# A conv norm beside attention: its order on GpSimd, its weights, and the rounds of the conv products

## The chip, the cores and the metric

The kernel runs on one core of one Trainium2 chip, as one program. The metric is the device time of one execution in microseconds (us). Before the change the median of 3 runs is 2595.43 us (2593.82 to 2599.15).

The core has five engines that run side by side and meet only at semaphores: TensorE (PE, with its weight loads as PEld), VectorE (DVE), ScalarE (ACT), GpSimd (POOL) and SyncE (SP), which here issues the DMAs. Each engine works through its own list strictly in order, so an instruction that waits holds back everything behind it on that engine.

## The reference

The program is two layers of a decoder trunk over 1040 tokens (16 meta tokens and 1024 others) of width 1024. The change lies in the first layer's mixer, which has two halves that are concatenated and go through one output projection:

```python
a = a_val * jax.nn.sigmoid(a_gate)
a = jax.nn.silu(layer_norm(causal_depthwise_conv(a, conv_w, conv_b), ln_g, ln_b))
...
o = sparse_index_attention(q, k, v, qi, ki, wi, topk).reshape(bsz, length, ATT_WIDTH)
return jnp.concatenate([a, o], axis=-1) @ w_out
```

`a` has 512 channels and a conv of width 31 along the tokens. Its layer norm is over the 512 channels of a token: subtract the mean, multiply by 1/sqrt(variance + eps), then times `ln_g` plus `ln_b`, then silu. The attention half has 8 heads of width 64; each query sees at most 256 picked keys. After the projection come the residual, a norm, and a two-level mixture of experts. The second layer is a recurrent block and experts of its own.

## The kernel before

**Where it lies.** `attention_and_conv` (line 1033) is one block of the program. Attention and the conv half share it: attention sets the rhythm, and the conv half is put beside it. Ahead of it the values are projected; behind it comes `mix_out` (line 1590), the output projection. A block ends for all engines together.

**Attention in rounds.** There are 72 steps, `STEPS` (line 952): 8 heads times 9 blocks of queries, block 0 with 16 rows and blocks 1 to 8 with 128. Block b sees 16 + 128 b keys. Within a head the blocks come in the order 0, 8, 1, 7, 2, 6, 3, 5, 4. So the widths of the scores, in order, are 16, 1040, 144, 912, 272, 784, 400, 656 and 528. TensorE, ScalarE and VectorE each run a loop over rounds n. In round n TensorE makes the scores of step n+3 (L1220, L1221), turns the exponentials of step n+1 into the other layout (L1231), then makes the values of step n (L1242). VectorE adds the mask and takes the maximum of step n+3 (L1368), takes the low halves of step n+1 (L1380) and adds up outputs (L1390, L1392). ScalarE makes the exponentials of step n+2 (L1314) and the high halves of step n+1 (L1325). Turned blocks pass through a ring of three PSUM banks, `t_ps`; conv products, means and variances use the same ring, in the order that `ring_order` (line 993) lists. Every 18 steps a pair of heads gets its denominators, from the steps 17, 35, 53 and 71 on.

**The heads' halves.** Queries and keys of a head come from DRAM into one buffer, `raw`, and GpSimd splits them into high and low parts, four instructions per head (`split`, L1143 and L1146). The split of head h waits for its load and for all scores of head h-2, whose place it takes. SyncE loads head h only after the split of head h-1.

**The conv half.** The channels lie as 32 groups. One group is five products on TensorE (`taps`, L1194), taken out with a bias by ScalarE (`take_conv`, L1285). Three groups come ahead of the rounds and 29 in the rounds of `GROUP_ROUNDS` (line 979), two of every three, up to round 42. SyncE loads each group's weights through a ring of three; `HEAD_BEFORE_BAND` says ahead of which of these loads a head's load stands. Heads 2 to 5 stand there; heads 6 and 7 come after the last conv group. The 32 groups are four tiles of eight groups, 128 partitions by 1040 elements each.

**The norm.** `MEAN_IN` puts the mean's products (L1201) behind every eighth group. The rest has fixed rounds (line 985), counted from `CONV_STEPS` = 43. GpSimd subtracts the mean from four tiles (L1161) once head 6 is split, then splits two blocks of projection weights (L1585, L1587), then head 7. ScalarE squares tile t in round 48 + t (L1293) into one of two spare tiles. TensorE sums the squares in round 49 + t (L1208). The root is in round 55 (L1296), the reciprocal in 56 (L1430). VectorE multiplies tile t by it in round 57 + t (L1435). In round 59 + t ScalarE makes tanh of the weighted tile in eight pieces, one per group, as each group has its own weight and bias (L1305); GpSimd applies half the weight and half the bias to the tile itself, eight instructions (L1152); VectorE makes (tanh + 1) times the tile in round 61 + t (L1439). The last of these is in round 64.

**What follows.** When all four tiles are done, SyncE stores the conv rows in eight DMAs (L1128). In `mix_out` SyncE first waits until all eight have landed, then loads the rows back in four DMAs (L3065), then loads projection weights 4 to 7 (L1652). TensorE starts there with attention's part, weight blocks 0 to 3, which are in SBUF already; the conv part needs the rows and blocks 4 to 7.

**The block's entry.** VectorE fills the three banks of `t_ps` with zeros (L1442) and signals `ready`; TensorE's first conv products wait for it.

## Time and profile before

| | us |
|---|---|
| median of 3 runs | 2595.43 |
| the profiled execution | 2595.57 |
| its span | 2593.8 |
| TensorE busy in the span | 2414.4 |
| VectorE busy | 2021.2 |
| ScalarE busy | 1684.7 |
| GpSimd busy | 649.3 |
| attention and conv block, about | 388 to 630 |

The span reaches from the first to the last instruction; the time of the execution is a little longer. Busy times of engines overlap each other, so they don't add up to the span. A row of a timeline gives the start, the time taken, engine, line, operation, output and inputs, and in brackets how long the engine stood idle before and what it then waited for. A row with a count of more than one merges instructions that follow on each other, and its time is that of all.

### The profile page before, as it was taken

What the parts mean: (1) busy time and instruction counts of PE and PEld (TensorE: products, weight loads), DVE (VectorE), ACT (ScalarE), POOL (GpSimd) and SP (SyncE); (2) the same over time, 40 slices, a digit from 0 to 9 for tenths busy, and PEclk for the clock granted to TensorE, in tenths of its full rate; (3) what the DMA queues carried; (4) which work ended last, traced back from release to release, by engine and by line L of the source; (5) the groups of instructions that cost most, each with busy time, mean ns of one, the idle gap of its engine ahead of it and who ended that gap; (6) DMA issues with size and microseconds to landing.
All of it is one profiled execution on the core that took longest, in us unless ns stands there. A gap on an engine that the chain in (4) does not pass through costs nothing. (4 is left out here: it accounts for less than half of the span.)

```text
span 2593.8 us, 37575 instructions
## 1 busy us (share of the span) xinstructions
PE 2414.4 (93%) x12649; PEld 2075.1 (80%) x12649; DVE 2021.2 (78%) x2592; ACT 1684.7 (65%) x1814; POOL 649.3 (25%) x485
## 2 busy tenths in 40 slices
PE   8989999986988999999999599998979999999997
PEld 8969978875767888888888499997868888888785
DVE  3788876766888999998998543447779998998886
ACT  3369836666117888878887465663147878877775
POOL 0105814362002222221222412120012222222223
PEclk9999999997988999999999699999979999999998
DMA  5503354324339699989898511114359699999994
GB/s 173 140 1 98 82 98 127 105 66 127 108 118 372 231 352 371 369 342 331 291 369 309 189 49 41 41 33 149 98 195 355 239 351 368 375 370 366 374 369 183
DMA packets 121517, 565.80 MB, mean 218 GB/s; under 512 B 23735, under 2 KB 32183, under 8 KB 72144
## 3 DMA queue, kind: packets, MB, share of 16 engines
q1 hardware_dynamic: 96304, 513.25, 54.7%
q0 software_dynamic: 25120, 51.36, 7.2%
q8 instruction: 53, 0.87, 0.1%
q14 instruction: 40, 0.33, 0.0%
HBM read 575.32 MB, written 73.28 MB: 250 GB/s over the span
## 5 line engine op out<-in xcount | busy, mean ns | idle before, releaser
L2251 DVE TENSOR_TENSOR e0wlo<-e0raw,e0whi 128x2048 fp32r<-128x2048 f32 x214 | 486.9, 2289 | 60.3 <-ACT e0whi L2099 60.3
L2099 ACT ACTIVATE e0whi<-e0raw 128x2048 fp32r<-128x2048 f32 x214 | 409.8, 1915 | 91.0 <-PE e0banks L94 77.4
L2251 DVE TENSOR_TENSOR e1wlo<-e1raw,e1whi 128x2048 fp32r<-128x2048 f32 x138 | 313.1, 2288 | 42.4 <-ACT e1whi L2099 42.3
L2099 ACT ACTIVATE e1whi<-e1raw 128x2048 fp32r<-128x2048 f32 x138 | 263.9, 1913 | 40.2 <-PE e1banks L94 33.5
L92 PE MATMUL e0banks<-e0whi,e0xh 128*128 128x512 f32 x576 | 231.0, 401 | 3.7 <-DVE e0xl L2256 3.7
L94 PE MATMUL e0banks<-e0whi,e0xl 128*128 128x512 f32 x576 | 225.9, 392 | 0.0
L93 PE MATMUL e0banks<-e0wlo,e0xh 128*128 128x512 f32 x576 | 225.6, 392 | 0.0
L2251 DVE TENSOR_TENSOR e_wu<-e1raw,e_wu 128x2048 fp32r<-128x2048 f32 x70 | 160.3, 2292 | 18.2 <-ACT e_wu L2099 18.0
L92 PE MATMUL odd_banks<-h2T_hi,odd_w_hi 128*128 128x348 f32 x480 | 171.5, 357 | 0.8 <-DVE h2T_lo L2571 0.5
L2099 ACT ACTIVATE e_wu<-e1raw 128x2048 fp32r<-128x2048 f32 x70 | 134.3, 1918 | 48.7 <-PE e1banks L94 29.2
L93 PE MATMUL odd_banks<-h2T_lo,odd_w_hi 128*128 128x348 f32 x480 | 155.2, 323 | 0.0
L94 PE MATMUL odd_banks<-h2T_hi,odd_w_lo 128*128 128x348 f32 x480 | 154.9, 323 | 0.0
L92 PEld LDWEIGHTS e0banks<-e0whi,e0xh 128*128 128x128 f32 x576 | 108.5, 188 | 33.7 <-issue 11.3
L94 PEld LDWEIGHTS e0banks<-e0whi,e0xl 128*128 128x128 f32 x576 | 108.5, 188 | 23.2
L93 PEld LDWEIGHTS e0banks<-e0wlo,e0xh 128*128 128x128 f32 x576 | 108.7, 189 | 20.7
L92 PE MATMUL e1banks<-e1whi,e1xh 128*128 128x512 f32 x280 | 115.6, 413 | 5.7 <-DVE e1xl L2256 5.5
L2504 DVE TENSOR_TENSOR odd_w_lo<-odd_w_raw,odd_w_hi 128x1024 fp32r<-128x1024 f32 x18 | 22.3, 1240 | 119.5 <-ACT odd_w_hi L2500 119.5
L92 PE MATMUL e0banks<-e0whi,e0hh 128*128 128x512 f32 x280 | 112.1, 400 | 0.0
L94 PE MATMUL e1banks<-e1whi,e1xl 128*128 128x512 f32 x280 | 110.5, 395 | 0.0
L93 PE MATMUL e1banks<-e1wlo,e1xh 128*128 128x512 f32 x280 | 110.3, 394 | 0.0
L94 PE MATMUL e1banks<-e_wu,e1xl 128*128 128x512 f32 x280 | 109.2, 390 | 0.0
L93 PE MATMUL e0banks<-e0wlo,e0hh 128*128 128x512 f32 x280 | 109.1, 390 | 0.0
(515 smaller groups left out, 6880.7 us busy)
## 6 DMA issues: line engine op xcount, KB each, us to landing
e0raw<-in_moe_w_gate SPq DMA_DIRECT2D x72, 1024.0 KB
e0raw<-in_moe_w_up SPq DMA_DIRECT2D x72, 1024.0 KB
e0raw<-in_moe_w_down SPq DMA_DIRECT2D x72, 1024.0 KB
e1raw<-in_moe_w_gate SPq DMA_DIRECT2D x70, 1024.0 KB
e1raw<-in_moe_w_up SPq DMA_DIRECT2D x70, 1024.0 KB
e1raw<-in_moe_w_down SPq DMA_DIRECT2D x70, 1024.0 KB
qki_w_raw<-in_w_even SPq DMA_DIRECT2D x22, 512.0 KB, 5.7
pre<-in_conv_band SPq DMA_DIRECT2D x32, 320.0 KB, 2.9
```

The source lines that it names most:

```text
L92: pe.matmul(out, stat[0], mov[0], start=start, stop=False)
L93: pe.matmul(out, stat[0], mov[1], start=False, stop=False)
L94: return pe.matmul(out, stat[1], mov[0], start=False, stop=stop)
L2099: act.activation(w_hi[i], raw[:, i, :], ACT.Copy).then_inc(hi_done[i], 1)
L2251: dve.tensor_tensor(w_lo[i], raw[:, i, :], w_hi[i].bitcast(F32), ALU.subtract).then_inc(lo_done[i], 1)
L2504: eng.tensor_tensor(self.w_lo[:, n % 2, :], self.raw[:, n % 2, :], self.w_hi[:, n % 2, :].bitcast(F32), ALU.subtract).then_inc(self.lo_don ...
```

## The change

Six things change in `attention_and_conv` and the constants ahead of it.

1. The 29 conv groups go into five of eight rounds in place of two of three, and end in round 45 in place of 42. `CONV_STEPS` becomes 46 and all rounds counted from it move.
2. `HEAD_BEFORE_BAND` counts rounds in a way that no longer needs a conv group in the head's own round. Head 6's load then stands ahead of the weights of group 31; only head 7's comes after the last group.
3. GpSimd splits head 7 ahead of the four subtractions, and the two blocks of projection weights at the very end.
4. GpSimd multiplies each tile by half the norm's weight, one instruction per tile, once ScalarE has squared it. VectorE's scaling waits for that. GpSimd adds half the bias after the scaling, again one instruction per tile. ScalarE's tanh is one instruction per tile, with neither scale nor bias, and waits for that addition.
5. Rounds after the change: mean of the last tile 47, squares 51 to 54, variances 53 to 56, root 58, reciprocal 59, scaling 60 to 63, tanh 63 to 66, product 64 to 67.
6. The zero fill of the three banks and the semaphore `ready` are gone.

```diff
-GROUP_ROUNDS = [n for n in range(N) if n % 3 != 2][:CG - FIRST_GROUPS]
+GROUP_ROUNDS = [n for n in range(N) if n % 8 not in (2, 4, 7)][:CG - FIRST_GROUPS]
...
-HEAD_BEFORE_BAND = {GROUP_IN[n] + BAND_RING: h for h in range(2, HEADS) for n in (NB * (h - 1) - 6,) if GROUP_IN.get(n, CG) + BAND_RING < CG}
+HEAD_BEFORE_BAND = {sum(m < n for m in GROUP_ROUNDS) + FIRST_GROUPS + BAND_RING: h for h in range(2, HEADS) for n in (NB * (h - 1) - 6,) if sum(m < n for m in GROUP_ROUNDS) + FIRST_GROUPS + BAND_RING < CG}
...
-CENTRE_AT, VAR_AT, ROOT_AT, SCALE_AT, SWISH_AT, OUT_AT = (CONV_STEPS + n for n in (4, 6, 12, 14, 16, 18))
+SQUARE_AT, VAR_AT, ROOT_AT, SCALE_AT, SWISH_AT, OUT_AT = (CONV_STEPS + n for n in (5, 7, 12, 14, 17, 18))
...
+        def each(row, a):
+            return row[:, a:a + W4].rearrange("p (g n) -> p g n", n=1).broadcast_to([P, W4, NPH])
...
-            def line(g):
-                pool.wait_ge(turned_on, g + 1)
-                pool.tensor_scalar(group(g), group(g), half[:, g:g + 1], half[:, CG + g:CG + g + 1], ALU.mult, ALU.add
-                                   ).then_inc(lined, 1)
...
             for h in range(1, HEADS):
-                if h == HEADS - 1:
-                    pool.wait_ge(mean_done, CT)
-                    for t in range(CT):
-                        pool.tensor_tensor(tile(t), tile(t), every(mean), ALU.subtract).then_inc(cen_done, 1)
-                    ahead.split_all(pool, out_hi, out_lo)
                 for part in range(4):
                     split(h, part)
+            pool.wait_ge(mean_done, CT)
+            for t in range(CT):
+                pool.tensor_tensor(tile(t), tile(t), every(mean), ALU.subtract).then_inc(cen_done, 1)
             pool.wait_ge(halved, 1)
-            for g in range(CG):
-                line(g)
+            for t in range(CT):
+                pool.wait_ge(sq_done, t + 1)
+                pool.tensor_tensor(tile(t), tile(t), each(half, W4 * t), ALU.mult).then_inc(weighted, 1)
+            for t in range(CT):
+                pool.wait_ge(normed, t + 1)
+                pool.tensor_tensor(tile(t), tile(t), each(half, CG + W4 * t), ALU.add).then_inc(lined, 1)
+            ahead.split_all(pool, out_hi, out_lo)
             pool.wait_ge(out_lo, ahead.split)
...
             def beside(n):
-                t = n - CENTRE_AT - 1
+                t = n - SQUARE_AT
...
                 if 0 <= t < CT:
-                    act.wait_ge(normed, t + 1)
-                    act.wait_ge(halved, 1)
+                    act.wait_ge(lined, t + 1)
                     if t >= 2:
                         act.wait_ge(swished, t - 1)
-                    for i in range(W4):
-                        g = W4 * t + i
-                        act.activation(spare[:, t % 2, i, :], group(g), ACT.Tanh, bias=half[:, CG + g:CG + g + 1],
-                                       scale=half[:, g:g + 1]).then_inc(turned_on, 1)
+                    act.activation(spare[:, t % 2, :, :], tile(t), ACT.Tanh).then_inc(turned_on, 1)
...
-                    dve.wait_ge(cen_done, t + 1)
+                    dve.wait_ge(weighted, t + 1)
                     dve.tensor_tensor(tile(t), tile(t), every(mean), ALU.mult).then_inc(normed, 1)
...
-                    dve.wait_ge(lined, W4 * (t + 1))
+                    dve.wait_ge(turned_on, t + 1)
...
-            for i in range(T_RING):
-                ins = dve.memset(t_ps[i][:], 0.0)
-            ins.then_inc(ready, 1)
```

## Rows read from the trace of the kernel before

**Rows 1.** Windows: stretch and length, busy times of engines, granted clock, DMA share, GB/s.
```profile
400.00:540.00 140.00, 131.28 (x1011) 122.45 (x1011) 96.86 (x245) 88.67 (x233) 56.98 (x22) 0.99 0.41 113
...
550.00:554.00 4.00, 3.96 (x20) 3.88 (x20) 1.42 (x3) 3.24 (x7) 4.00 (x3) 0.59 0.56 125
...
578.40:587.63 9.23, 6.75 (x41) 5.81 (x39) 9.16 (x18) 6.40 (x16) 2.19 (x3) 0.82 0.23 92
...
587.63:620.02 32.39, 20.45 (x101) 17.29 (x101) 20.93 (x45) 23.50 (x61) 14.09 (x30) 0.74 0.16 28
```

**Rows 2.** Timeline of VectorE, score steps 44, 49, 52, 68 and 71.
```profile
523.29 0.70 DVE L1368 CUSTOM_DVE_ANT_0 sm<-s_ps,score 128x528 f32<-128x528 f32 x1
...
537.46 0.42 DVE L1368 CUSTOM_DVE_ANT_0 sm<-s_ps,score 128x272 f32<-128x272 f32 x1
...
544.24 0.84 DVE L1368 CUSTOM_DVE_ANT_0 sm<-s_ps,score 128x656 f32<-128x656 f32 x1
...
612.73 0.97 DVE L1368 CUSTOM_DVE_ANT_0 sm<-s_ps,score 128x784 f32<-128x784 f32 x1 [0.21 <-PE s_ps L1221]
...
620.02 0.70 DVE L1368 CUSTOM_DVE_ANT_0 sm<-s_ps,score 128x528 f32<-128x528 f32 x1
```

**Rows 3.** Timeline at the block's entry.
```profile
388.30 1.07 ACT L1336 ACTIVATE q_hi_lo<-pre 128x1044 fp32r<-128x1044 f32 x1 [1.38 <-PEq L124]
...
390.18 6.52 PE L1194 MATMUL t_ps<-glu,pre 128*128 128x130 f32 x30 [3.95 <-DVE t_ps L1442]
```

**Rows 4.** Timeline of GpSimd, first and last of head 7's four splitting instructions.
```profile
565.79 2.86 POOL L1143 TENSOR_SCALAR q_hi_lo<-pre 128x1044 fp32r<-128x1044 f32 x1
...
574.15 2.42 POOL L1146 TENSOR_TENSOR k_lo<-pre,k_hi 128x1044 fp32r<-128x1044 f32 x1
```

**Rows 5.** Timeline from round 42 to the first variance products.
```profile
526.33 0.87 ACT L1325 ACTIVATE pT<-t_ps 128x512 fp32r<-128x512 f32 x2 [0.98 <-PE t_ps L1231]
...
531.27 1.95 PE L1201 MATMUL t_ps<-glu,const 128*128 128x130 f32 x16
...
546.61 8.75 POOL L1161 TENSOR_TENSOR glu<-glu,conv_mean 128x1040 f32<-128x1040 f32 x4
...
548.91 1.07 ACT L1293 ACTIVATE conv_spare<-glu 128x1040 f32<-128x1040 f32 x1 [5.88 <-POOL glu L1161]
...
550.03 3.60 PE L1208 MATMUL t_ps<-conv_spare,const 128*128 128x130 f32 x16 [4.73 <-ACT conv_spare L1293]
```

**Rows 6.** Timeline of scaling, tanh, line and product.
```profile
580.35 1.22 DVE L1435 TENSOR_TENSOR glu<-glu,conv_mean 128x1040 f32<-128x1040 f32 x1
...
602.54 3.20 ACT L1305 ACTIVATE conv_spare<-glu,conv_half 128x130 f32<-128x130 f32 x8 [1.57 <-DVE glu L1439]
...
603.13 3.51 POOL L1152 TENSOR_SCALAR glu<-glu,conv_half 128x130 f32<-128x130 f32 x8 [2.60 <-ACT conv_spare L1305]
...
607.56 0.66 PE L1231 MATMUL t_ps<-const,pr 128*128 128x128 f32 x2 [4.04 <-DVE pT L1380]
```

**Rows 7.** GpSimd and VectorE at once: timeline, and one line's durations (min/median/max ns).
```profile
585.44 9.26 POOL L1152 TENSOR_SCALAR glu<-glu,conv_half 128x130 f32<-128x130 f32 x16 [8.87 <-ACT conv_spare L1305]
...
1754.79 3.37 POOL L2963 TENSOR_TENSOR gate<-rg_t,gate 128x1040 f32<-128x1040 f32 x1 [5.33 <-ACT gate L2844]
...
L2950 DVE TENSOR_TENSOR gate<-rg_t,gate x3: 504/506/2509, 1756.0 to 1758.9; 128x348 f32<-128x348 f32 x2, 128x344 f32<-128x344 f32 x1
```

**Rows 8.** Timeline of the tail; DMA rates in 40 slices from 605 to 665 us.
```profile
611.27 1.24 DVE L1439 SCALAR_TENSOR_TENSOR glu<-conv_spare,glu 128x1040 f32<-128x1040 f32 x1
...
612.54 12.23 SPq L1128 DMA_DIRECT2D conv_rows<-glu  x8
...
630.19 1.76 SPq L3065 DMA_DIRECT2D glu<-conv_rows  x4
...
646.92 0.40 PE L92 MATMUL m_y<-m_whi,m_xhi 128*16 128x512 f32 x1 [2.97 <-DVE m_xlo L1716]
...
GB/s 0 0 0 0 0 36 90 138 153 186 161 124 193 131 182 37 0 144 352 355 361 391 396 412 401 347 399 331 160 5 0 0 0 0 0 0 197 249 3 0
```

More of the change, by code:

```diff
@@ L1054, in attention_and_conv @@
         hi0_done, hi_done, lo_done = d.sem("qk_hi0"), d.sem("qk_hi"), d.sem("qk_lo")
[L1055 removed]
+        s_mm, s_read, exp_done, t_mm, p_hi_done, t_free, pv_mm, low_done, o_added, o_done, rden_one, rden_done = (
             d.sem(n) for n in ("s_mm", "s_read", "exp_done", "t_mm", "p_hi", "t_free", "pv_mm", "o_low", "o_added",
[L1057 removed]
+                               "o_done", "rden_one", "rden_done"))
         padded, conv_mm, conv_done = (d.sem(n) for n in ("pT_padded", "conv_mm", "conv_done"))
[L1059 to L1060 removed]
+        mu_mm, mean_done, cen_done, sq_done, var_mm, var_done, std_done, rstd_done, weighted, normed, halved, turned_on, lined, swished = (
+            d.sem(n) for n in ("mu_mm", "mean_done", "cen_done", "sq_done", "var_mm", "var_done", "std_done", "rstd_done", "weighted", "conv_normed",
                                "halved", "tanh_done", "lined", "swished"))
@@ L1175, in bank_free @@
                 i = nth_use[use] - T_RING
-                kind, k = uses[i] if i >= 0 else ("none", 0)
+                if i < 0:
+                    return
+                kind, k = uses[i]
                 if kind == "turned":
@@ L1182, in bank_free @@
                     pe.wait_ge(mean_done, k + 1)
-                elif kind == "var":
+                else:
                     pe.wait_ge(var_done, k + 1)
-                else:
-                    pe.wait_ge(ready, 1)
             def taps(g):
@@ L1338, in _ @@
             act.activation(warm[:], const[:, C_ONE:C_ONE + 1], ACT.Exp)
-            act.wait_ge(ready, 1)
             act.wait_ge(padded, 1)
```

4 lines of the change are left out of this document (removed).

## The prediction

> **What bounds the kernel now.** The chip's one profiled run took 2595.57 us, of which 2593.8 are the span; the rest, 1.8 us, lies around it. Only the attention block (388 to 630 us) and the start of the output projection behind it can move, so I read those stages alone, first in the table of engine busy times by stretch [rows 1]. From 400 to 540 us TensorE is busy 131.28 of 140 us: it is the bound, and moving its work about gains nothing. From 550 to 554 its granted clock is 0.59, behind a gap. From 578.4 to 587.6 VectorE is full (9.16 of 9.23). From 587.6 to 620.0 nobody is full, and that stretch is the largest loss. The timeline then says what each gap waits for.
>
> For the working I count rounds. VectorE's score step m (L1368) stands at the head of round m-3, and its width tells m, so these rows date the rounds [rows 2]: R41 (start of round 41) 523.29, R46 537.46, R49 544.24, R65 612.73, R68 620.02. The last two stretches of [rows 1] run from R57 (578.40) to R60 (587.63) and from there to R68. A round with nothing beside it takes 2.45 us: R65 to R68 is 7.29 for three.
>
> **The start of the block.** Three fills of PSUM banks and TensorE's wait for them go. TensorE now begins at 390.18 after an idle 3.95 us, while ScalarE is in the block from 388.30 [rows 3]. TensorE could start at 388.4. The first scores stand behind 6.52 us of conv products on it, by whose end head 0's halves are long made. So 1.8 us go, with bounds 0 (something else holds the engine at the block's entry) and 3.4 (a stretch at half clock less). Everything up to round 45 is then 1.8 early. Nothing else changes there: 29 groups are spread over 46 rounds, not 43, each still five products, and TensorE is full. The groups' bank waits may shift by 1 us either way.
>
> **The head loads and splits.** Head 6's load no longer waits for the last conv group, and its split comes some 15 us earlier; TensorE never waited for that split, so it counts nothing. Head 7's load stands behind the last group (round 45) and two weight loads; it lands before round 50. Its split also needs all scores of head 5, step 53, which TensorE makes at the head of round 50, just ahead of VectorE's score step (I take 0.4 us).
>
> **The centring.** This is the step that I expect to be worse. The order on GpSimd is now head 7's split, then the four subtractions. Before: subtractions from 546.61, ScalarE waits 5.88 for the first, TensorE 4.73 [rows 5]. After: R50 = 537.46 - 1.8 - 1.95 (the last mean's products, 531.27 to 533.22, leave rounds 44 to 45) + 6.78 (three rounds, R46 to R49) + 1.95 (that mean, now in round 47) + 2.5 = 544.9. The split starts at 544.5 and takes 10.8 (565.79 to 576.57), the first subtraction 2.2 [rows 4, 5], so the first centred tile is there at 557.5. ScalarE reaches its square in round 51 about 4 us after those scores (score step at 523.29 in round 41, last copies ahead of the same place in round 42 at 526.33 + 0.87 [rows 2, 5]), at 548.3. It waits 9.2 us, 3.3 more than now. Queued behind it are the exponentials of step 54 and the copies of step 53. TensorE has one more set of scores ahead of its stop than now (about 1), so its gap grows from 4.7 to 7.3: +2.6. The gap of 4.73 was followed by a stretch at half clock, 1.2 GHz (mean 0.59 from 550 to 554), in which 16 variance products took 3.60 against 1.95 for 16 mean products of the same shape at full clock, 2.4 GHz [rows 1, 5]. I take one such cost more after the longer gap, +1.7, between 0 and 3.4.
>
> **Variances, root and scaling.** The squares of the third and fourth tile now wait for variance products of their own round, not of the round before: ScalarE loses up to 2 us twice, but TensorE's next turn needs an exponential issued a round earlier. 0, at most +2. The broadcast weighting on GpSimd has no row here; between 2.2 (the subtraction of this shape) and 3.51 (the eight small lines of a tile) each [rows 5, 6], four of them are done by about round 58 and are needed at 60: 0. The root with its two table loads moves from round 55 to 58; what it costs leaves the rounds before R57 and comes back behind it, so it cancels. The three scalings leave rounds 57 to 59, where VectorE was full: 3 x 2.45 = 7.35 in place of 9.23. Sum: -1.9.
>
> **Tanh, bias and product.** Now each tile has eight tanh pieces (3.20 us on ScalarE), eight lines on GpSimd (3.51) and one product on VectorE, chained through two spare tiles: all engines wait in turn, TensorE up to 4.04 us [rows 6]. R60 to R68 is 32.39 us. After it ScalarE does one tanh per tile; bounded by the square of that shape (1.07 [rows 5]) and by 3.20, I take 1.07, because it is the same engine with the same 1040 elements. GpSimd's bias addition runs three rounds ahead of the tanh. Then VectorE bounds rounds 60 to 67: 20.93 us of work in that stretch now [rows 1], plus three more scalings (1.22 each [rows 6]) is 24.6, and at a fill of 0.98, a little under the 9.16 of 9.23 before, 25.2. That is -7.2. The lower bound is 8 x 2.45 = 19.6, which is TensorE's pace; the upper one 8 x 3.6.
>
> **GpSimd beside VectorE.** These rounds now have GpSimd at work nearly all the time: bias additions in 61 to 64, then four weight splits of 2.4 to 2.8 in 65 to 68. The trace shows what that does. VectorE's product of two SBUF tiles in the second layer takes 2.509 us for a piece whose like takes 0.504, while GpSimd's 3.37 us operation from 1754.79 runs [rows 7]. Sixteen of the small lines take 9.26 when two scalings fall into them, against 2 x 3.51 [rows 6, 7]. So either engine holds up the other for a whole instruction. A scaling then comes 0.3 us before GpSimd's addition ends, three times; a product of two tiles comes 0.3 to 0.9 before a split ends, four times (2.6 to 2.8 less the 1.9 us from one product's end to the next one's turn): +3.5, between 0 and 7 x 2.0. By the Trainium skill ("SBUF — State Buffer", section "Who interferes with whom") a VectorE instruction contends with a GpSimd one that reads SBUF only if both its inputs are in SBUF. The long product in the trace fits that, and by this rule the sum holds 3.5; on the view that the engines run independently it would hold 0 and the forecast would be 2595.6.
>
> R68 after: 620.02 - 1.8 + 2.6 + 1.7 - 1.9 - 7.2 + 3.5 = 616.9, a gain of 3.1.
>
> **The tail.** The gain does not reach the end. The conv rows are finished at the end of round 67, not 64: at 616.7, where it is 612.51 now (611.27 + 1.24). Their eight stores are issued over 12.23 us and their traffic ends at about 628.0 [rows 8], 15.5 after the first. The projection's SyncE queue first waits for those stores, then loads the conv rows, then weight blocks 4 to 7. Now that queue starts at 630.19, 2.2 us after the stores land, because attention ends later still. After, they land at 632.2, and the queue starts at 632.4: +2.2. ScalarE waits for those weights there already, and TensorE 2.97 us for the first conv product (at 646.92 [rows 8]), so this delay is on the path in full. TensorE's early pieces fill 13.5 us, from shortly after 630.2 to 643.95; after, it enters at about 629.3 (616.7 + 12.2 of issuing stores), is through at 643 and idles some 6 us, not 2.97. The 4.73 us gap before brought half clock, the 2.97 one did not, so I add 1.5, between 0 and 3.4. Total: +2.2 + 1.5 = +3.7, 2599.3 by the profiled run, and 2599.1 by the median of 2595.43, which lies 0.14 lower. What comes behind in the program is fenced by block ends and shifts with it.
>
> **Rivals.** (1) *Faster: the rounds behind 60 run free.* If GpSimd's operations fall between VectorE's products (-3.5) and a round there takes 2.6 (20.8 for eight, another -4.4), R68 is 609.0, the stores land at 624.3 and the queue starts near 624.5: -5.7, 2589.7 with the median as base. For it: ScalarE's load falls by 4 x (3.20 - 1.07) = 8.5 us, and full clock may hold. Against it: VectorE alone sums to 3.1 per round. (2) *Slower: the port decides.* If each of the four products waits the 2.0 us seen in [rows 7], not 0.3 to 0.9, R68 moves 5.4 later and all of it counts in the tail: 2604.5. It decides from the point where VectorE's turn falls into the first half of a split. For it: GpSimd has no gaps in those rounds. Against it: the two engines fall into step after the first wait. (3) *No change: neither port nor clock costs anything, the centring as computed.* The conv rows are then finished at 611.5, land at 627.0, and the queue starts at 627.2: -3.0, 2592.4; with one of the two clock costs, 2594 to 2596. The later conv rows have eaten the gain. (4) That head 7's split is early enough for no wait at the centring would take step 53's scores before round 47; the code puts them in round 50, so I give it nothing.
>
> **Numbers.** Forecast (2597 to 2602) 0.40; rival 1 0.24; rival 2 0.20; rival 3 0.16. The least difference that this measurement can tell is about 0.2%, 5.2 us. Faster by more: two thirds of rival 1 and a quarter of rival 3, 0.20. Slower by more: rival 2 and the upper third of the forecast, 0.34. Within: 0.46. The range, 2589.5 to 2606.0, takes in both outer rivals' centres and the bounds of the start and the clock.
>
> **What would show it.** The wait before the first square at 8 to 10 us; TensorE's gap there near 7 and half clock behind it; the eight rounds from 60 at 25 to 30 us in place of 32.39; single scalings and products of VectorE (1.2 now) at 1.5 to 3; the first conv store 3 to 5 us later than 612.54 and the queue's restart right behind its landing; TensorE idle 5 to 8 us before the first conv product of the projection. I am wrong if the first store comes before 611, or if the loads of weights start while stores are still in flight.

## The result, and the profile after

The changed kernel takes 2602.35 us (median of 14 runs, 2597.55 to 2606.79); the kernel before, on the same chip, takes 2596.69 us (14 runs, 2593.14 to 2602.72). The ratio is 1.0025, with a 95% interval from 1.0017 to 1.0032. So it is slower by a quarter of a per cent, some 6 us. The forecast was 2599.1 us, or +3.7. Its range held the time, but it gave "within 0.2%" the largest chance, and the ratio came out just beyond that; its interval starts a little below 0.2%, so the side of that line is not certain.

The profiled execution has a span of 2600.0 us, 6.2 more than before. Two executions start the block at different times for reasons ahead of it: ScalarE's first instruction in it is at 388.30 before [rows 3] and at 385.87 after. All dates below in the form "+n" are therefore counted from that instruction. The part behind the block differs between single executions too: from TensorE's first product into `m_rk`, in the work behind the projection (670.91 before, 674.39 after), to the end of the span are 1922.9 us before and 1925.6 after, and 1922.7 to 1928.6 over all twelve traces. So the 6.2 us of the span are 2.4 less ahead of the block, 5.9 more in it and 2.7 more behind it, and only the 5.9 is explained here. Before, round 46 begins at +149.2, round 49 at +155.9, round 50, behind TensorE's stop, at +165.9, round 68 at +231.7, and the first conv store is issued at +224.2 [rows 2, 8].

This is the timeline of the kernel after, all engines, in the form of the rows of before. The score steps of VectorE (L1364) again date the rounds: 16x16 stands at the head of round -3, 272 wide at that of round 46, and the two rows of 528 at those of rounds 50 and 68.

```profile
385.87 1.08 ACT L1333 ACTIVATE q_hi_lo<-pre 128x1044 fp32r<-128x1044 f32 x1 [1.38 <-PEq L124]
...
385.89 5.24 PE L1195 MATMUL t_ps<-glu,pre 128*128 128x130 f32 x30 [2.09 <-PEq L124]
...
391.21 0.16 DVE L1364 CUSTOM_DVE_ANT_0 sm<-s_ps,score 16x16 f32<-16x16 f32 x1 [1.71 <-PE s_ps L1222]
...
533.98 0.42 DVE L1364 CUSTOM_DVE_ANT_0 sm<-s_ps,score 128x272 f32<-128x272 f32 x1
...
543.91 0.71 DVE L1364 CUSTOM_DVE_ANT_0 sm<-s_ps,score 128x528 f32<-128x528 f32 x1
...
543.97 2.86 POOL L1146 TENSOR_SCALAR q_hi_lo<-pre 128x1044 fp32r<-128x1044 f32 x1 [13.88 <-PE s_ps L1222]
...
554.83 8.75 POOL L1160 TENSOR_TENSOR glu<-glu,conv_mean 128x1040 f32<-128x1040 f32 x4
...
557.14 1.07 ACT L1294 ACTIVATE conv_spare<-glu 128x1040 f32<-128x1040 f32 x1 [10.14 <-POOL glu L1160]
...
558.56 0.19 PE L1232 MATMUL t_ps<-const,pr 16*16 16x16 f32 x1 [8.41 <-ACT pr L1311]
...
564.52 1.08 ACT L1294 ACTIVATE conv_spare<-glu 128x1040 f32<-128x1040 f32 x1 [2.67 <-PE t_ps L1209]
...
569.54 1.08 ACT L1294 ACTIVATE conv_spare<-glu 128x1040 f32<-128x1040 f32 x1 [1.87 <-PE t_ps L1209]
...
582.19 1.28 ACT L1297 ACT_TABLE_LOAD   x1
...
586.10 0.87 PE L1232 MATMUL t_ps<-const,pr 128*128 128x128 f32 x6 [1.84 <-ACT pr L1311]
...
586.63 0.69 DVE L1376 TENSOR_TENSOR pT<-t_ps,pT 128x512 fp32r<-128x512 f32 x1 [2.90 <-ACT pT L1322]
...
604.32 3.77 POOL L1578 TENSOR_SCALAR out_hi<-pre 128x1024 fp32r<-128x1024 f32 x1
...
615.20 0.70 DVE L1364 CUSTOM_DVE_ANT_0 sm<-s_ps,score 128x528 f32<-128x528 f32 x1
...
615.31 12.21 SPq L1131 DMA_DIRECT2D conv_rows<-glu  x8
...
631.58 1.76 SPq L3058 DMA_DIRECT2D glu<-conv_rows  x4
...
648.00 0.61 PE L92 MATMUL m_y<-m_whi,m_xhi 128*16 128x512 f32 x1 [6.71 <-DVE m_xlo L1709]
...
663.54 0.50 PE L92 MATMUL m_y<-out_hi,m_xhi 128*128 128x512 f32 x1 [0.65 <-DVE m_xlo L1716]
```

Read it from the top. TensorE starts with ScalarE, where it stood idle 3.95 us before [rows 3], and the first score step comes at +5.3. Round 46 then begins at 533.98, which is +148.1, and round 50 at +158.0. GpSimd has just begun to split head 7 (543.97), so its four subtractions start at 554.83 only, and ScalarE, whose list has the first square next, stands for 10.14 us. TensorE lacks an exponential that is queued behind that square and stands for 8.41. Round 68 begins at +229.3, 2.4 sooner than before. But the conv rows' first store is at +229.4, 5.2 later than before, because the last product is now three rounds later. The stores must land before the queue goes on (631.58, +245.7), and TensorE stands 6.71 us, not 2.97 [rows 8], before its first conv product, at +262.1.

The windows of the kernel after, with the same columns as [rows 1]:

```profile
400.00:540.00 140.00, 128.05 (x990) 118.29 (x989) 96.09 (x241) 86.75 (x229) 60.52 (x23) 1.00 0.43 114
...
558.50:563.50 5.00, 3.62 (x17) 3.54 (x18) 3.66 (x9) 3.29 (x8) 5.00 (x3) 0.50 0.05 16
...
578.65:589.00 10.35, 7.28 (x53) 6.28 (x51) 6.95 (x16) 8.74 (x17) 0.00 (x0) 0.93 0.00 1
...
589.00:615.90 26.90, 19.73 (x114) 17.66 (x114) 25.79 (x49) 17.35 (x38) 20.30 (x8) 0.84 0.00 1
...
648.00:652.00 4.00, 4.00 (x10) 1.42 (x11) 1.14 (x2) 1.07 (x1) 0.00 (x0) 0.50 0.19 74
```

The first line is a surprise: TensorE is busy 128.05 us of 140, where it was 131.28 [rows 1]. The second and the last show the granted clock at 0.50, the lower of its two levels (1.2 GHz), right behind the stops of 8.41 and 6.71 us. The third is rounds 57 to 59, 10.35 us where 9.23 stood, and there VectorE is no longer full. The fourth is rounds 60 to 67 and a little more: VectorE is busy 25.79 of 26.90, so the eight rounds, 26.2 us where they were 32.39, now have VectorE as their bound.

The durations of one tile's operations by line (count: least/median/most in ns, then the stretch):

```profile
L1431 DVE TENSOR_TENSOR glu<-glu,conv_mean x4: 1218/1222/1645, 590.0 to 600.7; 128x1040 f32<-128x1040 f32 x4
...
L1167 POOL TENSOR_TENSOR glu<-glu,conv_half x4: 1919/1930/3169, 591.3 to 602.4; 128x1040 f32<-128x1040 f32 x4
...
L1435 DVE SCALAR_TENSOR_TENSOR glu<-conv_spare,glu x4: 1231/1346/1957, 603.5 to 614.0; 128x1040 f32<-128x1040 f32 x4
...
L1303 ACT ACTIVATE conv_spare<-glu x4: 1067/1074/1083, 598.5 to 608.9; 128x1040 f32<-128x1040 f32 x4
```

Here one scaling is 0.42 us over its shortest and the four products exceed theirs by 0.96 in sum: VectorE pays about 1.4 us for GpSimd beside it. GpSimd pays too: one bias addition takes 3.169 in place of 1.93, and the first halves of the weight split 3.77 and 3.76 (604.32 in the timeline above) where they take 2.78 and 2.77 in the kernel before.

So the time went to four places: the rounds up to 46, which gave back most of what the sooner start and the moved mean had won; the root, which did not cancel; the later stores; and half clock behind a longer stop. In "+" dates the first conv product is 3.5 us late, and the last row of the timeline, the first product of the next block of tokens, is 5.9 late (+277.7 against 660.08 - 388.30 = +271.8).

### The profile page after: what moved, and what is told of

Read it like the earlier page. It is cut to its first block and busy times, and to the rows that moved or that the text cites. A ratio compares the mean times of both kernels' runs of the same rounds, so it can differ in the third digit from the quotient of the medians.

```text
span 2600.0 us, 37515 instructions
## 1 busy us (share of the span) xinstructions
PE 2407.2 (93%) x12649; PEld 2066.5 (79%) x12649; DVE 2023.1 (78%) x2589; ACT 1676.0 (64%) x1786; POOL 652.0 (25%) x461
```

## The experiments

Each kernel was profiled once and timed beside the kernel before on the same chip; ratios are to that kernel. A trace shows one execution, which need not be a typical one, so what the traces say is set beside the timed runs each time.

**The start alone.** The kernel before without the zero fill:

```diff
-            for i in range(T_RING):
-                ins = dve.memset(t_ps[i][:], 0.0)
-            ins.then_inc(ready, 1)
...
-            act.wait_ge(ready, 1)
...
-                else:
-                    pe.wait_ge(ready, 1)
```

> The kernel before with one edit of the change: the zero fill of the three banks and the wait for it are gone, all else as before. The changed kernel's trace has its first scores 5.34 us after the block's entry, against 8.48 before, 3.1 us sooner. Theory: that gain is real and in this kernel nothing behind it eats it, since the conv stores and the end of attention both move with it; the time falls by 2 to 3 us (ratio 0.9989 to 0.9992) and the score step of round 46 comes 3 us sooner after entry. Rival: what comes sooner at the entry is lost within the first heads whatever the pattern of the conv rounds (heads' loads, the clock's steps), since the changed kernel was only 1.05 us ahead by round 46; then the time is the same and round 46 is ahead by 1 us or less.

2595.25 us (11 runs) against 2595.55 (29 runs of before), ratio 0.9999 [0.9990, 1.0008]. In the trace the whole chain is 3 us sooner: first score step +5.3 in place of +8.5, round 46 +146.0 for +149.2, first store +222.1 for +224.2, the queue's restart +240.1 for +241.9, and in the projection

```profile
642.25 0.41 PE L92 MATMUL m_y<-m_whi,m_xhi 128*16 128x512 f32 x1 [2.25 <-DVE m_xlo L1712]
```

which is +255.5 where it was +258.6. So the edit does what it should inside the profiled block. The timed runs, whose interval reaches from -2.6 to +2.1 us, do not confirm a gain of 3, nor the 2 to 3 us (0.9989 to 0.9992) of the expectation: the mechanism came as expected, the time did not. The profiled execution took 2592.24 us, 3.0 less than the median of its own kernel, so it is one of the fast ones. Of the 3.3 us by which its span is shorter than before, 1.5 lie ahead of the block and 3.1 in it, and 1.3 are lost again behind it. What the typical execution does at the entry is not shown. One thing in the traces may bear on this, and it is an observation, not a cause shown: with TensorE ahead, the conv weights of a group can come late. TensorE waits 0.61 us for them in this trace, and in the combination's trace below such a wait costs 3 us.

**The pattern, and head 6's load.** The changed kernel with its groups in two of three rounds again, everything counted in rounds held:

```diff
-GROUP_ROUNDS = [n for n in range(N) if n % 8 not in (2, 4, 7)][:CG - FIRST_GROUPS]
+GROUP_ROUNDS = [n for n in range(N) if n % 3 != 2][:CG - FIRST_GROUPS]
...
-CONV_STEPS = GROUP_ROUNDS[-1] + 1
+CONV_STEPS = 46
...
-MEAN_IN = {GROUP_ROUNDS[W4 * (t + 1) - 1 - FIRST_GROUPS] + 2: t for t in range(CT)}
+MEAN_IN = {8: 0, 21: 1, 34: 2, 47: 3}
```

> The changed kernel with the conv products back in two of three rounds; the rounds of the mean, the norm and everything counted from them are held where the change put them. Before the norm the changed kernel had gained 3.1 us at the entry but was only 1.05 ahead at round 46, where one mean less should have made it 5.1. Theory: the five-of-eight pattern itself costs 2 to 4 us by waits around the banks; with the old pattern round 46 comes 2 to 4 us sooner after entry and the time falls from 1.0025 to 1.0010 to 1.0018 of before. Rival: the products fill TensorE whatever the pattern, and the loss is in the heads' loads or by chance of the clock; then round 46 and the time stay within 1 us of the changed kernel.

2608.25 us (5 runs), ratio 1.0055 [1.0042, 1.0068]: worse, not better. Round 46 is at +144.1, 4.0 sooner than with five of eight, so the pattern does cost that. But the edit also moved something I had not held: with these rounds head 6's load falls behind the last group's weights, as in the kernel before, and now two splits stand ahead of the subtractions. The timeline shows GpSimd's two splits, the first of which waited for its load, and ScalarE's wait:

```profile
530.65 2.86 POOL L1146 TENSOR_SCALAR q_hi_lo<-pre 128x1044 fp32r<-128x1044 f32 x1 [30.06 <-DMA pre<-rot]
...
549.11 2.86 POOL L1146 TENSOR_SCALAR q_hi_lo<-pre 128x1044 fp32r<-128x1044 f32 x1 [7.64 <-DMA pre<-rot]
...
562.22 1.07 ACT L1294 ACTIVATE conv_spare<-glu 128x1040 f32<-128x1040 f32 x1 [18.65 <-POOL glu L1160]
```

The expectation is missed, and the miss says what item 2 of the change is for: head 6's sooner load is what keeps the new order on GpSimd from costing 18.65 us of ScalarE in place of 10.14. The same kernel with that load put back by hand:

```diff
+HEAD_BEFORE_BAND[CG - 1] = 6
```

> Two of three rounds again in the changed kernel, as in the run before this one, but with head 6's load kept ahead of the weights of group 31. In that run the list of head loads had dropped head 6 with the old pattern, head 7's split began 8.5 us late, and ScalarE waited 18.65 us for the first centred tile. Round 46 was nevertheless 4.0 us sooner after entry (144.1 against 148.1). Theory: the five-of-eight pattern costs 4 us by itself and buys nothing but head 6's place in the list; with that place written out, round 46 stays at 144, the first square's wait is near 10 us, the first conv store starts at 225 us after entry in place of 229.4, and the time is 1.0008 to 1.0018 of before. Rival: the bands are then late for the later groups, the gain at round 46 is lost by round 50 and the time stays at 1.0025.

2600.41 us (11 runs), ratio 1.0020 [1.0010, 1.0029]. Round 46 is at +143.9 and round 68 at +226.7, where the changed kernel has +148.1 and +229.3; the wait before the first square is 10.13 again. The trace is 2.7 us sooner from round 50 on. The timed difference to the changed kernel, 0.0005 or 1.3 us, is inside both intervals. The first conv store is at +226.8, not the expected 225, and the ratio lies just above the expected 1.0008 to 1.0018.

**Place or length.** Five of eight could cost because the groups are spread over more rounds, or because of which rounds they are in. The head's blocks repeat every nine rounds, and three divides nine: the pattern of before leaves always the same three rounds of a head empty, 2, 5 and 8, while the one of eight drifts through all nine. Two kernels have 29 groups, the last in round 45, as the changed kernel has, but with fixed places. In both the heads' loads stand ahead of the same groups, at most one group sooner than in the changed kernel:

```diff
-GROUP_ROUNDS = [n for n in range(N) if n % 8 not in (2, 4, 7)][:CG - FIRST_GROUPS]
+GROUP_ROUNDS = [n for n in range(N) if n % 3 != 2 and n not in (9, 27)][:CG - FIRST_GROUPS]
...
+GROUP_ROUNDS = [n for n in range(N) if n % 3 != 1 and n not in (9, 27)][:CG - FIRST_GROUPS]
```

> The changed kernel with its 29 conv groups again ending in round 45, but in other rounds: all that are not 2, 5 or 8 in a head's nine, less rounds 9 and 27. Everything else is as in the changed kernel. Theory (place): a group costs most time in the rounds 2, 5 and 8 of a head's nine (the traces so far: 0.9, 1.2 and 1.4 us there by a fit over the rounds of five traces; 0.3 to 0.6 in rounds 0, 1 and 6), and the kernel before never put one there; then round 46 begins 145 to 146 us after the block's entry, not 148.1, and what follows is earlier by the same 2 to 3 us; time some 0.1% under the changed kernel's ratio of 1.0025. Rival (length): what costs is that the groups are spread over 46 rounds and end in round 45; then round 46 begins at 148 as in the changed kernel.

> As the run before it in this call, but the empty rounds are those numbered 1, 4 and 7 in a head's nine, less again rounds 9 and 27, so that rounds 2, 5 and 8 all carry a group (15 in all, where the changed kernel has 10). 29 groups, the last in round 45. Theory (place): round 46 begins 149 to 151 us after the block's entry, 1 to 3 later than in the changed kernel and 3.5 to 5 later than in the run before, and what follows is later by as much. Rival (length): 148, the same as both.

The first gives 2599.75 us (10 runs), ratio 1.0011 [1.0001, 1.0020], the second 2603.09 us (10 runs), ratio 1.0028 [1.0018, 1.0037]. These are their score steps at the head of round 46, first

```profile
532.70 0.42 DVE L1364 CUSTOM_DVE_ANT_0 sm<-s_ps,score 128x272 f32<-128x272 f32 x1
```

which is +144.4 (the block is entered at 388.30), and in the second kernel (entered at 388.16)

```profile
536.47 0.42 DVE L1364 CUSTOM_DVE_ANT_0 sm<-s_ps,score 128x272 f32<-128x272 f32 x1
```

which is +148.3. The same number of groups over the same 46 rounds differs by 3.9 us by place alone, and with rounds 2, 5 and 8 empty it is 3.7 below the changed kernel's +148.1 and within 0.5 of the two kernels that end in round 42 (+143.9 and +144.1). Length as the cause falls. The timed runs say the same: the two kernels were timed side by side, and by the ratios the second is 0.0017 or 4.4 us slower; by the spread of the ten runs of each, I estimate 3.7 us between their means, give or take 2.

Both expectations missed a little. The first kernel came out sooner (144.4) than the 145 to 146 expected. The second missed its 149 to 151: leaving 1, 4 and 7 empty costs as much as drifting. So it is not enough that the pattern repeats with the head; the second kernel's does. The pair also shows where the loss lies. Rounds 1 to 3 of a head carry two groups in both kernels, in 1 and 3 or in 2 and 3. In heads 1, 3 and 4, counted from 0, these three rounds take 7.35, 7.37 and 8.68 us in the first kernel and 9.27, 9.27 and 10.49 in the second, 1.8 to 1.9 more each time; in head 0 it is 1.4, and in head 2 the products of a mean fall here in the first kernel and not in the second. Rounds 7 and 8 carry one, and there the second kernel, which has it in 8, is 0.5 to 1.2 sooner in every head. So by this pair round 2 is the one to leave empty, and leaving 8 empty in place of 7 loses a little. No kernel with round 2 always empty and 8 always filled was run.

A coarser view comes from the distances between score steps. In three traces that share the changed kernel's pattern, with rounds 6 to 42 averaged by place in the head:

```
place in the head      0     1     2     3     4     5     6     7     8
us with a group      3.75  2.83  3.84  4.21  3.19  3.80  2.19  4.04  3.12
us without           3.54  2.28  3.00  2.23  1.89  2.42  1.67  3.00  1.34
difference            0.2   0.6   0.8   2.0   1.3   1.4   0.5   1.0   1.8
```

A group is never free and its price depends on the round: from 0.2 to 2.0 us. The differences also hold what neighbours pass on (with rounds 2, 5 and 8 empty, a round 3 with a group takes 3.12, not 4.21), so they neither add up nor rank the rounds by themselves: by this table round 3 is the dearest and round 2 cheaper than 4 or 7, where the pair of kernels found the loss at round 2.

**The weight split moved away from the products.** The changed kernel with the two blocks of projection weights split in the gap ahead of the bias additions:

```diff
+            ahead.split_all(pool, out_hi, out_lo)
             for t in range(CT):
                 pool.wait_ge(normed, t + 1)
                 pool.tensor_tensor(tile(t), tile(t), each(half, CG + W4 * t), ALU.add).then_inc(lined, 1)
-            ahead.split_all(pool, out_hi, out_lo)
```

> The changed kernel with GpSimd's split of the two blocks of projection weights moved ahead of the four bias additions, into the 18.7 us in which it stands idle. The products of VectorE in rounds 64 to 67 then have no GpSimd work beside them. Measured in the changed kernel: products of 1.96, 1.23, 1.46 and 1.23 us and one scaling of 1.65, in place of 1.23, so the port cost 1.4 us and not the 3.5 forecast. Theory: the four products go back to 1.23, rounds 60 to 68 take 25.2 to 25.9 us in place of 26.2, the first conv store comes 1 us sooner and the time falls by about 1 us, which this measurement hardly tells. Rival (the forecast's size): the time falls by 3.5 us.

2601.55 us (12 runs), ratio 1.0021 [1.0012, 1.0029]. Rounds 60 to 67 take 26.0 us where they took 26.2. The products by line in this kernel:

```profile
L1435 DVE SCALAR_TENSOR_TENSOR glu<-conv_spare,glu x4: 1231/1238/1956, 606.4 to 616.7; 128x1040 f32<-128x1040 f32 x4
```

Three of the four are undisturbed now. The first still takes 1.956 us: it runs beside the last bias addition (605.28 to 607.21), not beside a weight split, and so it did in the changed kernel. One scaling still takes 1.64, beside a bias addition as well. So the split away from the products removes only 0.23 of the 1.4 us, the third product's 1.46; the other 1.15 come from the bias additions and no run removes them. What the run does rule out is a gain of 3.5: the time falls by 0.0004 or 1 us, inside both intervals. The first conv store does not come sooner (+230.0 for +229.4; round 60 began 0.8 later already), so the expected 1 us there is not seen.

**The queue behind the stores.** The changed kernel, but SyncE loads weight blocks 4 to 7 before it waits for the conv stores:

```diff
-            if load_more is not None:
-                load_more(sp)
             for k in range(A, K):
...
                 sp.dma_start(raw[k % RAW], w_d[k * P:(k + 1) * P, :]).then_inc(loaded[k % RAW], 16)
+            if load_more is not None:
+                load_more(sp)
```

> The changed kernel with one edit in the output projection: SyncE loads weight blocks 4 to 7 first and only then waits for the conv stores and loads the rows back. In the changed kernel the queue stands 3.6 us (from 628.0 to 631.6) waiting for stores, and TensorE idles 6.71 us ahead of the first conv product, part of it followed by half clock. Theory of the tail (late conv rows push the weights' loads): the loads start at the block's entry, TensorE's wait ahead of the first conv product falls from 6.7 to 3 us or less, and the time falls by 3 to 5 us, to 1.0005 to 1.0015 of before. Rival: the conv rows themselves are what TensorE waits for (2.1 MB to be loaded after the stores land); then the wait stays near 6 us and the time within 1 us of the changed kernel.

2598.39 us (11 runs), ratio 1.0009 [1.0000, 1.0018]: 0.0016 or 4 us below the changed kernel. The timeline of the tail, the block entered at 388.33:

```profile
630.79 4.50 SPq L1643 DMA_DIRECT2D pre<-in_w_out  x4
635.34 2.26 SPq L3058 DMA_DIRECT2D glu<-conv_rows  x4
...
647.81 0.40 PE L92 MATMUL m_y<-m_whi,m_xhi 128*16 128x512 f32 x1 [3.54 <-DVE m_xlo L1709]
```

The weights are under way at +242.5, when the rows' stores have not all landed, TensorE's stop falls from 6.71 to 3.54, and its first conv product is at +259.5 in place of +262.1. So the wait for the stores is on the path, as the prediction's tail has it. The time lies in the expected 1.0005 to 1.0015; the stop stayed a little above the 3 us expected, and half clock still followed it (0.63 over 4 us).

**The order on GpSimd.** The changed kernel with the subtractions ahead of head 7's split, as the kernel before had them:

```diff
             for h in range(1, HEADS):
+                if h == HEADS - 1:
+                    pool.wait_ge(mean_done, CT)
+                    for t in range(CT):
+                        pool.tensor_tensor(tile(t), tile(t), every(mean), ALU.subtract).then_inc(cen_done, 1)
                 for part in range(4):
                     split(h, part)
-            pool.wait_ge(mean_done, CT)
-            for t in range(CT):
-                pool.tensor_tensor(tile(t), tile(t), every(mean), ALU.subtract).then_inc(cen_done, 1)
```

> The changed kernel with the four subtractions ahead of head 7's split, as before the change; all else as changed. Theory: the whole wait at the first square (10.1 us on ScalarE, 8.4 on TensorE) comes from the split standing in front; the subtractions now start when the mean is there, about 153.5 us after entry, and the first square of round 51 finds its tile. Round 57 comes at 184 in place of 192.8, the first conv store at 221 in place of 229.4, the stores land at 237, and the time is 4 to 6 us under the changed kernel by that (queue 8 sooner) and up to 2.4 more by the clock: 0.9985 to 1.0003 of before. Head 7's split still ends near 173, 20 us ahead of its use. Rival: TensorE is the bound there and a gap removed comes back as a wait for the variance products; then round 57 comes 4 us sooner or less, and the time falls by 2 us or less.

2590.81 us (11 runs), ratio 0.9984 [0.9973, 0.9995]: faster than the kernel before. In its timeline the first square has no wait at all, and everything behind is early (entered at 386.55):

```profile
547.48 1.07 ACT L1295 ACTIVATE conv_spare<-glu 128x1040 f32<-128x1040 f32 x1
...
604.69 12.12 SPq L1131 DMA_DIRECT2D conv_rows<-glu  x8
...
637.17 0.61 PE L92 MATMUL m_y<-m_whi,m_xhi 128*16 128x512 f32 x1 [5.67 <-DVE m_xlo L1710]
```

The first store is at +218.1 for +229.4 and the first conv product at +250.6 for +262.1. One order of two jobs on an engine that is a quarter busy costs 11.3 us in the trace and 10.6 by the ratios (0.0041), which is more than the whole change lost. The ratio is a little better than the expected 0.9985 to 1.0003, and the first store sooner than the expected 221; the rival of 2 us or less falls.

**The norm alone.** The kernel before, with its start, pattern, loads and its squares in round 48, but with weighting, bias and tanh per tile. GpSimd's list is: head 6, subtractions, weightings, head 7, the weight split, bias additions. The rounds are squares 48, variances 49, root 55, scaling 57, tanh 60, product 61. Of the constants, this is how they differ from the changed kernel's:

```diff
-SQUARE_AT, VAR_AT, ROOT_AT, SCALE_AT, SWISH_AT, OUT_AT = (CONV_STEPS + n for n in (5, 7, 12, 14, 17, 18))
+SQUARE_AT, VAR_AT, ROOT_AT, SCALE_AT, SWISH_AT, OUT_AT = (CONV_STEPS + n for n in (5, 6, 12, 14, 17, 18))
```

> The kernel before with the norm per tile alone: weights beside the variance, one tanh per tile, bias added per tile, tanh one round later; subtractions, weighting, head 7's split, the projection weights' split in this order on GpSimd, so that it is idle beside VectorE's products. Entry, pattern, head loads and the projection as before; the norm ends in round 64 as before. Theory: rounds 57 to 64 take about 3.2 us each and 65 to 67 take 2.45, 33 us in place of 41.6, the first conv store comes 8 us sooner, attention ends 8 us sooner, and since the norm still ends at round 64, the queue behind attention restarts 8 us sooner as well: 0.9965 to 0.9975 of before. Rival: ScalarE's tanh was never the cost, TensorE and the clock were, and the rounds keep 36 us or more; then 0.9985 or above.

2587.78 us (11 runs), ratio 0.9968 [0.9958, 0.9978]. Its timeline, entered at 386.41:

```profile
553.55 7.62 POOL L1163 TENSOR_TENSOR glu<-glu,conv_half 128x1040 f32<-128x1040 f32 x4
...
602.67 12.04 SPq L1131 DMA_DIRECT2D conv_rows<-glu  x8
...
635.90 0.40 PE L92 MATMUL m_y<-m_whi,m_xhi 128*16 128x512 f32 x1 [3.11 <-DVE m_xlo L1714]
```

The rounds up to 60 are as before (+200.3 for +199.3), and round 65 is at +216.4 for +224.4: the gain is all in the rounds in which tanh, bias and product were chained. The last product is in round 64, as before, so nothing of it is lost in the tail: first store +216.3 for +224.2, first conv product +249.5 for +258.6. Both the ratio and the trace are as expected. In this kernel the norm per tile is a good change; in the changed kernel the rest of the edit cost more than it gave.

**Everything that helped, together.** The changed kernel without its fill, with two of three rounds and head 6's load ahead of group 31, subtractions and weightings ahead of head 7, the weight split ahead of the bias additions, variances one round sooner, and the loads of weights ahead of the wait:

```diff
+HEAD_BEFORE_BAND[CG - 1] = 6
-SQUARE_AT, VAR_AT, ROOT_AT, SCALE_AT, SWISH_AT, OUT_AT = (CONV_STEPS + n for n in (5, 7, 12, 14, 17, 18))
+SQUARE_AT, VAR_AT, ROOT_AT, SCALE_AT, SWISH_AT, OUT_AT = (CONV_STEPS + n for n in (5, 6, 12, 14, 17, 18))
```

> All that the runs point to, together: no fill at the entry, two of three rounds, head 6's load ahead of the weights of group 31, subtractions and weighting ahead of head 7's split, the projection weights' split in GpSimd's idle time, the norm per tile with its end in round 64, weight blocks 4 to 7 loaded ahead of the wait for the conv stores. Theory: the gains add up, since each lies on the path at another place: 3.2 us at the entry, some 6 at the centring (the 5.9 us wait and a stretch at half clock), 8 in the norm: 15 to 18 us, 0.9932 to 0.9945 of before. Rival: once the waits are gone TensorE bounds the whole block, and the gains overlap: 8 to 10 us, 0.996 to 0.997.

2579.45 us (5 runs), ratio 0.9937 [0.9922, 0.9952]: 16 us below the kernel before, 23 below the changed one. Its timeline, entered at 388.27:

```profile
419.76 2.22 PE L1197 MATMUL t_ps<-glu,pre 128*128 128x130 f32 x10 [1.94 <-DMA pre<-in_conv_band]
...
597.29 12.22 SPq L1132 DMA_DIRECT2D conv_rows<-glu  x8
...
614.91 4.50 SPq L1645 DMA_DIRECT2D pre<-in_w_out  x4
...
630.03 0.40 PE L92 MATMUL m_y<-m_whi,m_xhi 128*16 128x512 f32 x1 [0.57 <-DVE m_xlo L1711]
```

The first store is at +209.0 and the first conv product at +241.8, 16.9 us sooner than before, with a stop of only 0.57. The time is as expected, though the gains did not all come: the first line is where it still loses. Round 15 is at +56.7, where the three other kernels with this start and pattern have +53.3 to +53.6. All but 0.5 us of that arises in round 7, 7.3 us long where theirs are 4.3 to 4.7. TensorE waited 1.94 us for a group's weights there, where they waited 0.26, 0.31 and 0.61 at the same place, and then ran at a granted clock of 0.56:

```profile
419.76:423.00 3.24, 3.23 (x16) 3.24 (x17) 0.00 (x0) 0.07 (x1) 3.16 (x2) 0.56 0.07 13
```

## Why the prediction came out as it did

The sum said that round 68 would begin at +228.6 (616.9 - 388.30); it began at +229.3. That is close, and it hides several misses that nearly cancel.

1. **The start: -1.8 forecast, -3.1 measured.** Within the bounds. The idle time went as computed, and the conv products themselves ran 5.24 us in place of 6.52: the granted clock over them was 0.67 where it was 0.54 over the 6.52, so less of them fell into a stretch at half clock (1.2 GHz), the term that I had left in the bounds. In timed runs the start alone shows no gain that can be told from zero.

2. **The pattern: 0 +/- 1 forecast, +4.0 measured.** This is the step that failed. It took the rounds as interchangeable, because TensorE was busy 131.28 of 140 us [rows 1] and "moving its work about gains nothing". A share of 94% over 140 us is an average over rounds of which some have room and others don't. What a group costs had to be read per round, from the distances of score steps, and by its place in the head's nine. The pair of kernels with fixed places shows it; by round 46 the changed kernel was 1.1 sooner than the kernel before, where the start (3.1) and the moved mean (1.95) would have made it 5.1.

3. **Rounds 46 to 49: +11.2 forecast, +9.9 measured**, so 1.3 less. The allowance of 2.5 us a round for the last two was too much.

4. **The centring.** The mechanism was right and its size about so: ScalarE waited 10.14 us (forecast 9.2), TensorE 8.41 (7.3), and half clock followed, 0.50 from 558.5 to 563.5. What the forecast did not see is how much this one order decides: I worked out its price against the kernel before, which had a wait of 5.88 at the same place, and did not ask what no wait at all would be worth. The kernel with the subtractions first answers 10.6 to 11.3 us.

5. **The variances: 0, at most +2.** ScalarE did lose 2.67 and 1.87 us at the third and fourth square, the two waits named. They lie in rounds 50 to 56, which took 34.8 us where the sum had 36.0, so nothing of them shows on the path beyond what was counted.

6. **The root: "it cancels" forecast, +1.8 measured.** Rounds 57 to 59 took 10.35 us for 7.35, and rounds 50 to 56 gave back 1.2, all of which I put down to the root's leaving. VectorE stood 2.90 and TensorE 1.84 us behind ScalarE's tables. With three scalings gone from these rounds nothing else filled them.

7. **Rounds 60 to 67: 25.2 + 3.5 forecast, 26.2 measured.** VectorE is the bound, and the 25.2 is good. The port term was too large: 1.4 us of lengthened scalings and products, not 3.5, and the kernel that moves the weight split away gains 0.2 in these rounds, as it should: only 0.23 of the 1.4 came from the split. By the Trainium skill ("SBUF — State Buffer", section "Who interferes with whom") a VectorE instruction with two inputs in SBUF contends with a GpSimd one that reads SBUF, and who issues first holds up the other. The traces agree, a scaling of 1.645 and a product of 1.957 us against 1.22 and 1.23, and a bias addition of 3.169 against 1.93. The prediction's "only if" is too narrow: that section of the Trainium skill excepts instructions in a 2-port mode; the sum does not rest on it. What I got wrong is how often, and beside what: I let all seven of VectorE's instructions be held up, the four products by weight splits, and three were. The 1.645 and the 1.957 ran beside bias additions and only the 1.46 beside a split. GpSimd's own lengthened instructions show that elsewhere it was GpSimd that stood.

8. **GpSimd's new operations.** The bound was 2.2 to 3.51 us for a tile; it took 1.93, below the lower end. Nothing hung on it. Tanh per tile took 1.07, as taken.

9. **The tail: +2.2 and +1.5 forecast.** The mechanism held: the first store (615.31) is 2.77 us later than before by the profile's own times and 5.2 in "+" dates, the queue starts right behind the landing, TensorE stands 6.71 us (forecast some 6), and the clock falls behind it (0.50 from 648 to 652). The sizes came out as +3.8 at the queue's restart, of which 1.0 is the sum's error at the rows' end and 0.6 the stores, 16.27 us from the first one's issue to the restart for 15.7, and +2.4 for the clock, the amount by which the first conv product's lateness of 3.5 has grown to 5.9 at the next block of tokens. Before, the clock had stayed full behind the stop of 2.97, as this window of that kernel shows:

```profile
646.92:650.92 4.00, 4.00 (x18) 1.69 (x19) 1.16 (x2) 1.07 (x1) 0.00 (x0) 1.00 0.21 71
```

Steps 2, 6 and 9 put the time beyond the forecast and steps 1, 3 and 7 took some of it back. Of the rivals, "the port decides" lies near the measured time (2604.5), but by luck: it has the four products wait 2.0 us each, and they were lengthened by 0.96 us in all. "The rounds behind 60 run free" had half of its mechanism right, no port cost worth naming, but VectorE's own sum of 3.1 us a round stood, as said against it. The chance of 0.46 for "within 0.2%" rested on taking the pattern as free; with its 4 us in the sum and nothing else changed, the forecast would have been 2603. That the sum missed R68 by only 0.7 is luck: +4.0 for the pattern and +1.8 for the root stand against -1.3 for the start, -1.3 for rounds 46 to 49 and -2.5 for rounds 60 to 67.

What stays open: why the timed runs don't show the 3 us of the start, which are plain in one trace. For the pattern the kernel with fixed places shows its gain in the timed runs too (0.0014 or 3.6 us under the changed kernel), the one with two of three rounds and head 6's load only 1.3; that difference is within the intervals. The wait for a group's weights, 1.94 us in the combination's trace and 0.26 to 0.61 in three others with the same start and pattern, falls eight rounds behind the start, where a sooner start would have to hold; how often it is long was not measured. Why a group in round 2 of a head costs so much, and what the 1.15 us of contention with the bias additions are worth in time, was not tested either.

## What to carry to other kernels

When work is spread over rounds of a loop whose rounds differ, its price is that of the rounds it lands in. A busy share over many rounds doesn't show it, and a pattern that repeats with the loop is not cheap for that reason alone: read the length of the rounds with the work in one place and in another, and move it out of the dear ones. On an engine that is mostly idle, the order of two jobs still sets what a full engine waits for; before costing a new order against the old one, ask what the wait would be with neither in the way. And a stage made shorter pays by as much as its last result comes sooner: the norm per tile gave 8 us where its last product kept its round. In the changed kernel that product moved back three rounds and the centring was late as well, and the first store came 5.2 us later.

## What the runs showed of the hardware

- On GpSimd a broadcast weighting or bias addition of a 128x1040 float32 tile took 1.93 us, less than the subtraction of the same shape (8.75 for four, 2.19 each) and little more than half of the eight small lines it replaces (3.51 [rows 6]). The two broadcast along different dimensions: the weight along a token row, the mean along the groups.
- The lengthening by contention goes both ways: on VectorE from 1.22 to 1.65 and 1.96 in the changed kernel and to 2.11 with the norm alone, on GpSimd from 1.93 to 3.17 and from 2.77 to 3.77.
- Stops of TensorE of 6.71 and 8.41 us were followed by a granted clock of 0.50 for 4 to 5 us. But the length of a stop alone did not tell: behind the 1.94 us in the combination the clock was 0.56 over 3.2 us, behind the 3.11 with the norm alone 0.62 over 4 us, behind the 2.97 of the kernel before 1.00 over 4 us and behind the 2.25 without the fill 1.00 as well.
